# Depthwise convolution of a two-block transformer kernel: four channel tiles on GpSimd instead of three on GpSimd and one on VectorE

## The chip, the cores and the metric

The kernel runs on one core of a Trainium2 chip. The metric is the device time of one execution in microseconds (us), as the median of several runs; one further execution was taken with the hardware profiler. Engines are named as the profile names them: PE is TensorE (matmuls), PEld its weight loads, DVE is VectorE, ACT is ScalarE, POOL is GpSimd, SP issues the DMAs.

## The reference

Two transformer blocks run one after the other on 256 tokens of width 1024. The first has attention, a pooling mixer and a gated feed-forward layer. The second has a mixing layer with two branches, an output projection, and a layer of 16,384 small experts (PEER), which takes more than half of the time. The change lies in the mixing layer. Its first branch is the convolution branch, cut to what matters:

```
def conformer_conv(p_conv, w_dw, b_dw, ln_w, ln_b):
    a, b = split(p_conv, 2)
    y = a * sigmoid(b)                       # 256 tokens x 512 channels
    y = depthwise causal conv, 31 taps, + b_dw
    mu, var = mean and variance over the 512 channels
    return silu((y - mu) * rsqrt(var + eps) * ln_w + ln_b)
```

Its second branch is an RWKV-7 recurrence over the 256 tokens, computed in chunks of 64: Gram matrices of the keys, the inverse of a triangular matrix by repeated products (called Neumann in the kernel), then products that give a state for each chunk and the output. Both branches are joined and go through the output projection `w_out_2`.

## The kernel before, in words

Activations lie with channels on the 128 partitions and tokens along the free dimension. So the 512 convolution channels are four tiles of 128 x 256, and a tap is a shifted view of the padded input `cy` (four tiles of 286 columns, the first 30 zero) times one weight for each partition. The result is summed up in `co` (four tiles of 256). In the trace both are called arena, like nearly all working buffers, so operations are told apart by their line.

Every engine has its own list of instructions and runs it in order; semaphores (`wait_ge`, `then_inc`) set the order between engines. `own.after(x)` marks x on the engine's own semaphore and waits for it at once. Fixed orders that bear on the change:

- **DVE.** It multiplies the gated input into `cy` (L1091), starts the four tiles of `co` with tap 0 and the bias (L1095, semaphore `conv_begun`), masks the Gram matrices (L1115, source in PSUM), makes four starting matrices from SBUF operands (L1120, which release PE by `neu_start`), and then takes each product of the Neumann steps that needs a sum or a copy from PSUM (L1131, L1133, L1136; 24 in all). After each of these 24 the helper `conv_taps(1)` puts in one of the 30 remaining taps of channel tile 3 (L1102), and `conv_taps(31)` after the loop does the rest. Then come eight operations on SBUF operands (L1141 and L1142, in turn), two copies of PE's product m1 (L1146), and two copies of its product w1 (L1149), for the second of which PE waits, too.
- **POOL.** It subtracts to make low parts of weights (L1378) until the input projection has ended, waits for three of the four tiles to be begun, and does taps 1 to 30 of channel tiles 0 to 2: for each tap one product of all three tiles into `tap_product` (L1407, the weight broadcast along the tokens) and one addition to `co` (L1408), each with a wait for itself. At the end it posts `conv_out`. Its next work belongs to the query projection `w_q`, later on.
- **PE.** It does the Gram products (L1673), the Neumann products (L1690, with transposes at L1688), m1 (L1697), its transpose (L1702), w1 (L1708), then waits for the copies of w1 and does m2 (L1714), the chunk products (L1723, L1731, L1732), and then waits for the convolution:

```
pe.wait_ge(S("conv_out"), 1)            # POOL: tiles 0 to 2
pe.wait_ge(S("conv_begun"), 34)         # DVE: tile 3, 4 starts + 30 taps
for f in range(4):
    m = pe.matmul(bank[1][:, 0:TOK], ones, co[:, f], start=f == 0, stop=f == 3)
m.then_inc(S("ln_mean"), 1)
```

  This last matmul (L1740) sums the channels for the mean. Behind it in PE's list stand the state products (L1746), the sum of squares (L1750), the output of the recurrence (L1758, L1771 to L1774), its group norm (L1778, L1783) and the output projection (L1420 to L1422).
- **ACT.** It copies the other Neumann products (L686), m1's transpose (L691) and m2 (L695), squares the centred `co` (L699), and so on in the order of the steps above.

Of the kernel before, what the change touches and what calls it, by code (L numbers as in the profile page):

```python
# [23 lines left out]
ALU = mybir.AluOpType  # L24
AX = mybir.AxisListType.X

P = 128
TOK = 256
# [140 lines left out]
def build(nc, ins, out):  # L169
    with ExitStack() as ctx:  # L170
# [33 lines left out]
        def V(name, n=1, at=0):  # L204
            return vec[:, COL[name] + at:COL[name] + at + n]
# [5 lines left out]
        def C(name, n=None):  # L211
            a = CAT[name] - KEPT
            return arena[:, a:a + (n or dict(CONSTS)[name])]
# [16 lines left out]
        def tiles(ap, n, w=TOK):  # L230
            return ap.rearrange("p (n t) -> p n t", n=n, t=w)
# [35 lines left out]
        B = Arena(PAST)  # L267
# [14 lines left out]
        cy = tiles(B(4 * 286), 4, 286)  # L282
        co = tiles(B(4 * TOK), 4)
# [4 lines left out]
        zt, bt, kt_, vt = (tiles(B(2 * 512), 2, 512) for _ in range(4))  # L288
        lora_sb = B(1024)
        rstd2 = B(TOK)  # L290
        tap_product = tiles(B(3 * TOK), 3)

        def unit():
            return U(2048).rearrange("p (b h s) -> p b h s", b=4, h=4)
# [79 lines left out]
        S = sem  # L374
# [445 lines left out]
        def _(dve):  # L820
            own = Chain(dve, S("dve_step"))
# [272 lines left out]
            for f in range(4):  # L1094
                dve.tensor_scalar(co[:, f], cy[:, f, 0:256], V("conv_dw_w_2", 1, 31 * f), V("conv_dw_b_2", 1, f), ALU.mult, ALU.add)\  # L1095
                   .then_inc(S("conv_begun"), 1)
            taps = iter(range(1, 31))

            def conv_taps(count):
                for _, tap in zip(range(count), taps):  # L1100
                    dve.wait_ge(S("conv_begun"), 3 + tap)
                    dve.scalar_tensor_tensor(co[:, 3], cy[:, 3, tap:tap + 256], V("conv_dw_w_2", 1, 31 * 3 + tap), co[:, 3], ALU.mult, ALU.add)\  # L1102
                       .then_inc(S("conv_begun"), 1)


            def mask(name):
                return C(name).rearrange("p (a s) -> p a s", a=1).broadcast_to([P, 4, 128])
# [15 lines left out]
            for s, step in enumerate(NEUMANN):  # L1123
                for b in range(4):
                    for k, (lhs, rhs, dst, how) in enumerate(step):
                        if how == "act":
                            continue
                        dve.wait_ge(S("neu_prod"), PROD[s, b, k])
                        src = bank[2 * b + k][:, :].rearrange("p (h s) -> p h s", h=4)
                        if how == "copy":  # L1130
                            dve.tensor_copy(MAT[dst][:, b], src).then_inc(S("neu_dve"), 1)  # L1131
                        elif how == "eye":
                            dve.tensor_tensor(MAT[dst][:, b], src, ident.rearrange("p (a s) -> p a s", a=1).broadcast_to([P, 4, 128]), ALU.add)\  # L1133
                               .then_inc(S("neu_dve"), 1)
                        else:
                            dve.tensor_tensor(MAT[dst][:, b], src, MAT[rhs][:, b], ALU.add).then_inc(S("neu_dve"), 1)  # L1136
                        conv_taps(1)
            conv_taps(31)

            for f in range(4):  # L1140
                own.after(dve.scalar_tensor_tensor(bon[:, f], bon[:, f], V("rwkv_gn_b_2", 1, f), gg[:, f], ALU.add, ALU.mult))  # L1141
# [228 lines left out]
        @block.gpsimd  # L1370
        def _(pool):
            own = Chain(pool, S("pool_step"))

            def lo_part(b, i=0):

                pool.wait_ge(hi_ready, b + 1 + RING * i)
                pool.wait_ge(chunk_used, b - RING + 1 + RING * i)
                pool.tensor_tensor(w_lo[:, b % RING], raw[:, b % RING], w_hi[:, b % RING].bitcast(F32), ALU.subtract)\  # L1378
                    .then_inc(lo_ready, 1)


            pool.wait_ge(S("tile_taken"), 16)
            pool.wait_ge(S("consts_landed"), 16)
            own.after(pool.tensor_tensor(pw1[:, :, 1:272], upool[:, :, 1:272], upool[:, :, 0:271], ALU.add))
            own.after(pool.tensor_tensor(pw2[:, 1:4, 3:272], pw1[:, 1:4, 3:272], pw1[:, 1:4, 1:270], ALU.add))
            own.after(pool.tensor_tensor(pw1[:, 2:4, 7:272], pw2[:, 2:4, 7:272], pw2[:, 2:4, 3:268], ALU.add))
            own.after(pool.tensor_tensor(pw2[:, 3:4, 15:272], pw1[:, 3:4, 15:272], pw1[:, 3:4, 7:264], ALU.add))
            ic = C("inv_count").rearrange("p (g t) -> p g t", g=4)
            for g, w in enumerate((pw1, pw2, pw1, pw2)):
                own.mark(pool.tensor_tensor(w[:, g, 16:272], w[:, g, 16:272], ic[:, g], ALU.mult))  # L1390
            own.wait()
            for g, w in enumerate((pw1, pw2, pw1, pw2)):
                own.mark(pool.tensor_tensor(w[:, g, 16:272], w[:, g, 16:272], upool[:, g, 16:272], ALU.subtract))
            own.wait()
            pool.sem_inc(S("pooled"), 1)

            pool.wait_ge(lo_ready, MIX + AHEAD)
            with pool.Fori(0, 5) as i:
                for p in range(RING):
                    lo_part(MIX + p + AHEAD, i)  # L1400
            for p in range(20, 22):
                lo_part(MIX + p + AHEAD)

            pool.wait_ge(S("conv_begun"), 3)
            weight = V("conv_dw_w_2", 4 * 31).rearrange("p (f k) -> p f k", f=4)
            for tap in range(1, 31):
                own.after(pool.tensor_tensor(tap_product, cy[:, 0:3, tap:tap + 256], weight[:, 0:3, tap:tap + 1].broadcast_to([P, 3, TOK]), ALU.mult))  # L1407
                own.after(pool.tensor_tensor(co[:, 0:3], co[:, 0:3], tap_product, ALU.add))  # L1408
            pool.sem_inc(S("conv_out"), 1)

            pool.wait_ge(lo_ready, W_Q + AHEAD)
            with pool.Fori(0, (16 + POOL_SPLITS) // RING) as i:
                for p in range(RING):
                    lo_part(W_Q + p + AHEAD, i)
# [3 lines left out]
        def _(pe):  # L1418
# [26 lines left out]
            def modulation(count):  # L1445


                for _, n in zip(range(count), ada_steps):
                    pe.wait_ge(ada_landed[n % ADA_RING], 16 * (n // ADA_RING + 1))
                    k, g = n % KT, n // KT  # L1450
                    if k == 0 and g >= 2:
                        pe.wait_ge(S("ada_read"), g - 1)
                    for e in range(2):
                        r = slice(64 * (k % 2) + 32 * e, 64 * (k % 2) + 32 * e + 32)
                        m = pe.matmul(bank[6 + g % 2][r, :], c_wide[:, k, 0:32], ada_raw[:, n % ADA_RING, e * 512:e * 512 + 512],  # L1455
                                      start=k < 2, stop=k >= KT - 2)
                    m.then_inc(S("ada_used"), 1)
                    if k == 3 and g:
                        modulation_turn(g - 1)
# [208 lines left out]
            for n, ((l, r), _) in enumerate(GRAM):  # L1668
                for b in range(4):
                    if n >= 2:  # L1670
                        pe.wait_ge(S("gram_masked"), 4 * (n - 2) + b + 1)
                    for k in range(4):
                        m = pe.matmul(bank[2 * b + n % 2][:, k * P:k * P + P], fm(feat[l], b, k), fm(feat[r], b, k), start=True, stop=True)  # L1673
                    m.then_inc(S("gram"), 1)
            pe.wait_ge(S("neu_start"), 1)
            for s, step in enumerate(NEUMANN):
                for b in range(4):
# [6 lines left out]
                    for k, (lhs, rhs, dst, how) in enumerate(step):  # L1684
# [6 lines left out]
                        m.then_inc(S("neu_prod"), 1)  # L1691

            pe.wait_ge(S("neu_act"), sum(h == "act" for s_ in NEUMANN for *_, h in s_) * 4)
            for t in range(2):
                for h in range(8):
# [39 lines left out]
            pe.wait_ge(S("w1"), 2)  # L1735

            pe.wait_ge(S("conv_out"), 1)
            pe.wait_ge(S("conv_begun"), 34)
            for f in range(4):
                m = pe.matmul(bank[1][:, 0:TOK], ones, co[:, f], start=f == 0, stop=f == 3)  # L1740
            m.then_inc(S("ln_mean"), 1)
# [230 lines left out]
```

## Time and profile before

| | us |
|---|---|
| median of 3 runs | 1688.21 (1687.31 to 1688.25) |
| profiled execution, its device time | 1687.09 |
| its span, first to last instruction | 1685.0 |
| PE busy | 1518.0 (90%) |
| DVE busy | 1092.5 (65%) |
| ACT busy | 791.2 (47%) |
| POOL busy | 299.6 (18%) |

The times of day below are us from the start of the span. Busy time is an average over stages with different limits: most of the span is the two projection and expert stages in which PE is nearly always busy. The convolution lies between 586 and 717 us. A group of rows says for instructions of one line how many there are and how long one takes; a timeline row gives start, duration, engine, line, shapes, and in brackets the idle time before it and what ended it. The time that an instruction on POOL or DVE shows includes what it waits for the memory.

### The profile page before, as it was taken

The page shows a single profiled execution, that of the slowest core. Times are in us where ns is not written, and L with a number is a line of the kernel's source. Part 1 is how long each engine was busy: PE and PEld are TensorE (multiplying, and loading weights), DVE is VectorE, ACT ScalarE, POOL GpSimd, SP SyncE. Part 2 cuts the span into 40 slices and gives each one's busy share as a digit, 9 for nine tenths or more (in the row PEclk, how much of TensorE's full clock was granted, in tenths as well). Part 3 has the DMA queues.
Part 4 walks back from the last instruction along what each step waited for, and adds up shares of the span by engine and source line. Part 5 has one row for each costly group of instructions (what it writes and reads, how often), then busy time and mean ns, then how long its engine had stood idle before and what let it go on. Part 6 is the DMA issues. An engine that isn't in the chain of part 4 may idle for free.

```text
span 1685.0 us, 30214 instructions
## 1 busy us (share of the span) xinstructions
PE 1518.0 (90%) x10762; PEld 1377.5 (82%) x10762; DVE 1092.5 (65%) x1794; ACT 791.2 (47%) x1464; POOL 299.6 (18%) x150
## 2 busy tenths in 40 slices
PE   5986888999969769778999999888888999999997
PEld 5982267999969769758999999888888888888886
DVE  5446236666669768654997486777777655555554
ACT  5550124656646413034444455555555554545453
POOL 0300000000007699401788400000000000000000
PEclk9997998999979879689999999999999999999999
DMA  6555853455534400005555553333333655555552
GB/s 241 183 196 201 263 168 114 160 180 184 180 125 147 136 1 1 1 1 176 162 176 185 182 187 124 113 113 114 113 113 115 223 191 195 192 194 190 196 189 73
DMA packets 68345, 252.60 MB, mean 150 GB/s; under 512 B 7584, under 2 KB 7840, under 8 KB 67488
## 3 DMA queue, kind: packets, MB, share of 16 engines
q1 hardware_dynamic: 67104, 245.40, 44.3%
q10 hardware_dynamic: 1152, 5.98, 0.9%
q8 instruction: 61, 1.00, 0.2%
q14 instruction: 28, 0.23, 0.0%
HBM read 249.25 MB, written 2.10 MB: 149 GB/s over the span
## 4 chain that ended last, share of the span: by engine, by line
PE 65%; DVE 16%; ACT 9%; issue 6%; DMA 3%; SPq 0%; DVEq 0%; ACTq 0%
PE bank L1855 21%; PE bank L1420 13%; PE bank L1421 12%; PE bank L1422 12%; DVE xres L1286 5%; ACT xres L761 4%; ACT w_hi L462 4%; DMA arena<-in_ada 3%; DVE arena L1102 2%; PE bank L1690 1%; PE bank L1455 1%; DVE arena L886 1%; DVE arena L1115 1%; DVE arena L1028 1%; DVE arena L1029 0%
## 5 line engine op out<-in xcount | busy, mean ns | idle before, releaser
L1420 PE MATMUL bank<-x_hi,w_hi 128*128 128x256 f32 x2128 | 622.4, 292 | 29.0 <-DVE x_lo L862 8.4
L831 DVE TENSOR_TENSOR w_lo<-raw,w_hi 128x1024 fp32r<-128x1024 f32 x342 | 420.9, 1231 | 309.5 <-ACT w_hi L462 305.9
L1421 PE MATMUL bank<-x_lo,w_hi 128*128 128x256 f32 x2128 | 610.0, 287 | 0.0
L1422 PE MATMUL bank<-x_hi,w_lo 128*128 128x256 f32 x2128 | 609.5, 286 | 0.0
L462 ACT ACTIVATE w_hi<-raw 128x1024 fp32r<-128x1024 f32 x416 | 437.9, 1053 | 208.7 <-PE bank L1855 167.5
L1420 PEld LDWEIGHTS bank<-x_hi,w_hi 128*128 128x128 f32 x2128 | 415.4, 195 | 33.4 <-issue 22.2
L1421 PEld LDWEIGHTS bank<-x_lo,w_hi 128*128 128x128 f32 x2128 | 416.4, 196 | 0.4
L1422 PEld LDWEIGHTS bank<-x_hi,w_lo 128*128 128x128 f32 x2128 | 415.8, 195 | 0.0
L1378 POOL TENSOR_TENSOR w_lo<-raw,w_hi 128x1024 fp32r<-128x1024 f32 x74 | 181.9, 2465 | 573.9 <-ACT w_hi L462 573.8
L1855 PE MATMUL bank<-w_hi,x_hi 128*128 128x512 f32 x508 | 156.6, 390 | 0.0
L1855 PE MATMUL bank<-w_lo,x_hi 128*128 128x512 f32 x508 | 156.5, 390 | 0.0
L1855 PE MATMUL bank<-w_hi,x_lo 128*128 128x512 f32 x508 | 156.5, 389 | 0.0
L761 ACT ACTIVATE xres<-xres,i0T 128x128 f32<-128x128 f32 x256 | 81.8, 390 | 128.1 <-DVE xres L1286 128.1
L1855 PEld LDWEIGHTS bank<-w_lo,x_hi 128*128 128x128 f32 x508 | 95.4, 188 | 19.8
L1855 PEld LDWEIGHTS bank<-w_hi,x_hi 128*128 128x128 f32 x508 | 95.4, 188 | 19.8
L1855 PEld LDWEIGHTS bank<-w_hi,x_lo 128*128 128x128 f32 x508 | 95.4, 188 | 19.6
L1821 PE MATMUL bank<-xres 128*128 128x128 f32 x512 | 73.6, 287 | 36.0 <-ACT xres L761 36.0
L1821 PEld LDWEIGHTS bank<-xres 128*128 128x128 f32 x512 | 62.1, 191 | 47.7 <-ACT xres L761 47.7
L755 ACT ACTIVATE arena<-bank 128x256 f32<-128x256 f32 (+32 forms) x123 | 39.6, 322 | 89.0 <-PE bank L1422 89.0
L1286 DVE TENSOR_TENSOR xres<-kept,bank 128x1024 f32<-128x1024 f32 x64 | 77.6, 1213 | 0.0
L1690 PE MATMUL bank<-arena 128*128 128x128 f32 x448 | 54.3, 282 | 15.4 <-DVEq L1122 12.5
L1690 PEld LDWEIGHTS bank<-arena 128*128 128x128 f32 x448 | 52.5, 197 | 16.8 <-DVEq L1122 12.7
(300 smaller groups left out, 1678.7 us busy)
## 6 DMA issues: line engine op xcount, KB each, us to landing
raw<-in_u SPq DMA_DIRECT2D x128, 512.0 KB, 3.5
raw<-in_v SPq DMA_DIRECT2D x128, 512.0 KB, 3.5
raw<-in_w_in SPq DMA_DIRECT2D x54, 512.0 KB, 3.5
arena<-in_ada SPq DMA_DIRECT2D x48, 512.0 KB, 4.4
raw<-in_w_up SPq DMA_DIRECT2D x44, 512.0 KB, 3.5
raw<-in_w_down SPq DMA_DIRECT2D x22, 512.0 KB, 3.5
raw<-in_w_out SPq DMA_DIRECT2D x16, 512.0 KB, 3.5
raw<-in_w_q SPq DMA_DIRECT2D x16, 512.0 KB, 3.5
```

What stands on the lines that cost most here:

```text
L462: act.activation(w_hi[:, s], raw[:, s], ACT.Copy).then_inc(hi_ready, 1)
L755: m = act.activation(h_chunk(n)[:, built // 4:], by_four(b[:, built:TOK]), ACT.Gelu)
L761: m = act.activation(hot[:, g % 2, 0, k], hot[:, g % 2, 0, k], ACT.Copy, scale=gT[:, 4 * g + k:4 * g + k + 1])
L831: dve.tensor_tensor(w_lo[:, s], raw[:, s], w_hi[:, s].bitcast(F32), ALU.subtract).then_inc(lo_ready, 1)
L1286: dve.tensor_tensor(hot[:, g % 2], iota.rearrange("p (c k s) -> p c k s", c=1, k=1).broadcast_to([P, 2, 4, 128]), e, ALU.is_equal)\
L1378: pool.tensor_tensor(w_lo[:, b % RING], raw[:, b % RING], w_hi[:, b % RING].bitcast(F32), ALU.subtract)\
L1420: pe.matmul(o, w, xh, start=start, stop=False, skip_group_check=True)
L1421: pe.matmul(o, w, xl, start=False, stop=False, skip_group_check=True)
L1422: return pe.matmul(o, wl, xh, start=False, stop=stop_, skip_group_check=True)
L1690: m = pe.matmul(o, MAT[lhs][:, b, u], MAT[rhs][:, b, u], start=True, stop=True)
L1821: m = pe.matmul(bank[6 + g % 2][:, k * P:k * P + P], hot[:, g % 2, 0, k], hot[:, g % 2, 1, k], start=True, stop=True)
L1855: m = pe.matmul(bank[4 + 2 * a + half][:, :], left, right[:, s, half * 512:half * 512 + 512], start=begins, stop=ends, skip_group_check=True)
```

## The change

The product buffer on POOL grows from three to four tiles, so that each of POOL's 30 products and 30 additions covers 1024 columns instead of 768. The helper `conv_taps`, its 24 calls in the Neumann loop and the final call are taken out of DVE's list, so that DVE issues 30 instructions fewer. POOL waits for all four starts instead of three, and PE no longer waits for the taps on DVE. `tap_product` is the last buffer of its arena, and nothing else moves.

```
-        tap_product = tiles(B(3 * TOK), 3)
+        tap_product = tiles(B(4 * TOK), 4)
...
-            taps = iter(range(1, 31))
-
-            def conv_taps(count):
-                for _, tap in zip(range(count), taps):
-                    dve.wait_ge(S("conv_begun"), 3 + tap)
-                    dve.scalar_tensor_tensor(co[:, 3], cy[:, 3, tap:tap + 256], V("conv_dw_w_2", 1, 31 * 3 + tap), co[:, 3], ALU.mult, ALU.add)\
-                       .then_inc(S("conv_begun"), 1)
...
-                        conv_taps(1)
-            conv_taps(31)
...
-            pool.wait_ge(S("conv_begun"), 3)
+            pool.wait_ge(S("conv_begun"), 4)
...
-                own.after(pool.tensor_tensor(tap_product, cy[:, 0:3, tap:tap + 256], weight[:, 0:3, tap:tap + 1].broadcast_to([P, 3, TOK]), ALU.mult))
-                own.after(pool.tensor_tensor(co[:, 0:3], co[:, 0:3], tap_product, ALU.add))
+                own.after(pool.tensor_tensor(tap_product, cy[:, :, tap:tap + 256], weight[:, :, tap:tap + 1].broadcast_to([P, 4, TOK]), ALU.mult))
+                own.after(pool.tensor_tensor(co[:, :], co[:, :], tap_product, ALU.add))
...
             pe.wait_ge(S("conv_out"), 1)
-            pe.wait_ge(S("conv_begun"), 34)
```

## Rows read from the trace of the kernel before

**Rows 1.** The page: its span, and the chain that ended last, by engine.
```profile
span 1685.0 us, 30214 instructions
...
PE 65%; DVE 16%; ACT 9%; issue 6%; DMA 3%; SPq 0%; DVEq 0%; ACTq 0%
```

**Rows 2.** Timeline of PE around the convolution's end.
```profile
685.37 4.20 PE L1708 MATMUL bank<-arena 128*128 128x64 f32 x32
697.43 7.09 PE L1714 MATMUL bank<-arena 128*128 128x64 f32 x32 [7.86 <-DVE arena L1149]
...
712.58 3.78 PE L1740 MATMUL bank<-arena,kept 128*128 128x256 f32 x8
```

**Rows 3.** Timeline of POOL, 585 to 700 us: start, duration, line, shapes.
```profile
587.37 1.57 POOL L1407 TENSOR_TENSOR arena<-arena,vec 128x768 f32<-128x768 f32 x1 [1.02 <-DVE arena L1095]
...
590.90 1.47 POOL L1407 TENSOR_TENSOR arena<-arena,vec 128x768 f32<-128x768 f32 x1
592.45 1.81 POOL L1408 TENSOR_TENSOR arena<-arena 128x768 f32<-128x768 f32 x1
594.34 1.47 POOL L1407 TENSOR_TENSOR arena<-arena,vec 128x768 f32<-128x768 f32 x1
...
611.52 1.80 POOL L1407 TENSOR_TENSOR arena<-arena,vec 128x768 f32<-128x768 f32 x1
...
644.17 1.53 POOL L1407 TENSOR_TENSOR arena<-arena,vec 128x768 f32<-128x768 f32 x1
...
647.74 1.54 POOL L1407 TENSOR_TENSOR arena<-arena,vec 128x768 f32<-128x768 f32 x1
...
692.00 1.86 POOL L1408 TENSOR_TENSOR arena<-arena 128x768 f32<-128x768 f32 x1
```

**Rows 4.** Groups of POOL's instructions: busy, mean ns of one, idle before.
```profile
L1408 POOL TENSOR_TENSOR arena<-arena 128x768 f32<-128x768 f32 x30 | 56.0, 1868 | 2.4
L1407 POOL TENSOR_TENSOR arena<-arena,vec 128x768 f32<-128x768 f32 x30 | 45.8, 1528 | 3.3 <-DVE arena L1095 1.0
```

**Rows 5.** POOL's line L1378, 860 to 900 us: ns min/median/max, first and last start.
```profile
L1378 POOL TENSOR_TENSOR w_lo<-raw,w_hi x15: 2402/2407/2414, 858.4 to 898.7; 128x1024 fp32r<-128x1024 f32 x15
```

**Rows 6.** Timeline of POOL, 60 to 125 us, in the first block's pooling mixer.
```profile
67.91 2.00 POOL L1384 TENSOR_TENSOR arena<-arena 128x1084 f32<-128x1084 f32 x1 [67.46 <-ACT arena L516]
...
74.47 0.74 POOL L1387 TENSOR_TENSOR arena<-arena 128x257 f32<-128x257 f32 x1
```

**Rows 7.** Timeline of DVE, 585 to 715 us.
```profile
586.23 1.38 DVE L1095 TENSOR_SCALAR arena<-arena,vec 128x256 f32<-128x256 f32 x4 [0.15 <-DVE arena L1091]
...
610.58 7.37 DVE L1120 TENSOR_TENSOR arena<-arena,kept 128x512 f32<-128x512 f32 x4
...
674.99 12.11 DVE L1102 SCALAR_TENSOR_TENSOR arena<-arena,vec 128x256 f32<-128x256 f32 x7
687.03 1.68 DVE L1141 SCALAR_TENSOR_TENSOR arena<-arena,vec 128x256 f32<-128x256 f32 x1
688.75 1.78 DVE L1142 TENSOR_SCALAR arena<-arena,vec 128x256 f32<-128x256 f32 x1
...
694.44 0.35 DVE L1142 TENSOR_SCALAR arena<-arena,vec 128x256 f32<-128x256 f32 x1
...
696.69 1.28 DVE L1149 COPY arena<-bank 128x512 f32<-128x512 f32 x2
...
713.42 0.29 DVE L1166 COPY arena<-arena 128x256 f32<-128x256 f32 x1
```

**Rows 8.** Stretches of PE: us, busy (instructions), granted clock, DMA share, GB/s.
```profile
716.00:717.00 1.00, 1.00 (x15) 0.51 0.00 0
717.00:718.00 1.00, 0.27 (x8) 1.00 0.00 0
```

**Rows 9.** Stretches of all engines: PE, PEld, DVE, ACT, POOL busy, clock, DMA.
```profile
616.00:618.00 2.00, 0.00 (x0) 0.00 (x0) 1.95 (x2) 0.00 (x0) 1.92 (x2) 0.50 0.00 0
...
621.00:622.00 1.00, 1.00 (x9) 1.00 (x9) 0.00 (x0) 0.27 (x1) 0.92 (x2) 0.80 0.00 0
```

## The prediction

> **What bounds the kernel now.** I read the page first: its chain of waits runs 65% on PE and 16% on DVE, and nothing of it on POOL [rows 1]. So POOL's convolution is hidden today, and the question is by how much. The timelines of PE and POOL answer that. POOL ends its last addition at 692.00 + 1.86 = 693.9 [rows 3]; PE starts the matmul that reads the convolution (L1740) at 712.6 [rows 2]. The reader should see that this matmul starts with no idle time noted before it: PE is busy with m2 and the chunk products until then, so the convolution is ready 712.6 - 693.9 = 18.7 us early. What delays PE in this stretch is DVE: PE stands 7.9 us before m2 (L1714) until DVE has copied w1 (L1149) [rows 2]. DVE is late there because after the last Neumann product it does seven taps in one row (12.1 us from 675.0) and then L1141 and L1142 [rows 7].
>
> The timelines of DVE and POOL, side by side, show how the two share the memory. L1142 takes 1.78 us while POOL works and 0.35 us after POOL has ended [rows 7]. An operation of DVE with only SBUF operands, beside a working POOL, ends about when POOL's current instruction ends: DVE waits for it, and POOL loses little. A pair of POOL (product and addition) takes 594.34 - 590.90 = 3.44 us with no tap beside it and 647.74 - 644.17 = 3.57 us with taps beside it [rows 3]. DVE operations with a PSUM source don't show this.
>
> **The change part by part.**
>
> *POOL's 30 pairs at 1024 columns.* The trace of before has no addition or product of this kernel's convolution at 1024 columns, so I bound both. Undisturbed, the addition takes 1.81 us and the product 1.47 us at 768 columns [rows 3]. Upper end, in proportion to the columns: 1.81 x 4/3 = 2.41 and 1.47 x 4/3 = 1.96. Lower end, with a fixed part: the two rows of the pooling mixer give (2.00 - 0.74) / (1084 - 257) = 1.52 ns a column, and so a fixed part of 0.74 - 257 x 0.00152 = 0.35 us; then the addition is 0.35 + 1.46 x 4/3 = 2.30 and the product 0.35 + 1.12 x 4/3 = 1.84 [rows 3, 6]. The nearest row for the addition is POOL's own two-input operation at 1024 columns: 2.40 to 2.41 us, 15 times [rows 5]. It lies on the proportional end, so I take 2.39 for the addition, and 1.94 for the product, which has the same number of columns and today costs 0.81 of the addition. Between two instructions lie 0.08 us (592.45 - 590.90 - 1.47) [rows 3], twice in a pair. A pair is 2.39 + 1.94 + 0.16 = 4.49 us (bounds 4.30 and 4.53), where it was 3.44.
>
> *POOL's start.* It now waits for the fourth start of `co`, which ends at 586.23 + 1.38 = 587.6 instead of 587.3 [rows 7]: start at 587.7, 0.3 us later.
>
> *What DVE still does to POOL.* Today the 30 pairs run from 587.4 to 693.9, 106.5 us, where 30 x 3.44 = 103.2; the other 3.3 us are DVE's. Of these, the four operations of L1120 stretch four POOL instructions by 1.80 - 1.47 = 0.33 each, 1.3 in all [rows 3, 7]; the rest, 2.0 us, belongs to the taps and to the first of L1141 and L1142. The taps go. L1120 stays (1.3), and now all eight of L1141 and L1142 fall beside POOL, 0.13 / 2 = 0.07 each, 0.5. So 1.8 us in the changed kernel, bounds 0 (POOL undisturbed) and 3.3 (as today).
>
> *Sum for POOL.* 587.7 + 30 x 4.49 + 1.8 = 724.2. With 0.1 us for the semaphore and the wait (POOL's first product starts that long after L1095 ends, 587.37 against 587.3 [rows 3, 7]), PE can start L1740 at 724.3.
>
> *DVE and PE without the taps.* The seven taps behind the Neumann loop (12.1 us) go. But L1120, L1141 and L1142 wait for POOL instructions that are longer now. Eight operations take one POOL instruction each, on average 4.49 / 2 + 0.07 = 2.31 us; with a partial first wait and 0.4 us for the last itself that is 1.2 + 7 x 2.31 + 0.4 = 17.8 us, where they take 8.5 now: from 687.0 to 696.7, less two copies of 0.6 us that lie ahead of L1149 [rows 7]. L1120's four, 7.4 us now [rows 7], take three full waits of 2.0 and become about 3 x 0.5 = 1.5 us longer, and PE's Neumann products start that much later. DVE's copy of w1 therefore comes 12.1 - (17.8 - 8.5) - 1.5 = 1.3 us earlier, and up to 3 us more where PE no longer waits for single DVE results between the products. PE reaches its wait for the convolution at 708 to 712 instead of 712.4. This gain is real and is worth nothing, because PE then stands until 724.3. It is also the cover of every error in this paragraph: DVE would have to be over 12 us later than I have it before it counts.
>
> *What is late next.* Everything behind L1740 on PE, DVE and ACT (mean, squares, output of the recurrence, output projection, experts) follows from it in the same order as before. DVE's copy L1166 at 713.4 [rows 7] waits for at most one POOL instruction and is done before 724. So the rest moves as a block by 724.3 - 712.6 = 11.7 us, and no later stage has slack to give it back: the chain behind is PE and DVE work. DMAs for the next weights are issued by ring position and have been issued long before.
>
> *The two waits and the buffer.* The removed wait of PE for 34 has been met at about 687 and costs nothing now. One kilobyte more of SBUF for each partition costs no time.
>
> *The clock.* PE is granted half of its clock (1.2 of 2.4 GHz) when L1740 starts and full clock from 717.0, 4.4 us later [rows 2, 8]. After an idle stretch it was the same or better: it stood idle at half clock before 618.1 and had full clock from about 621.4, 3.4 us later (0.80 granted between 621 and 622) [rows 9]. So the longer idle stretch before L1740 takes nothing more than -0.5 to +1 us; I take 0.
>
> *Sum.* 1687.1 + 11.7 = 1698.8 us against the profiled execution. That one lies 1.1 us under the median of the runs, so on their scale it is 1699.9; I say 1699.5.
>
> The trace shows POOL's product, with a broadcast weight, cheaper than its addition, 1.47 against 1.81 us [rows 3]. The Trainium skill, page "GPSIMD Engine Reference", section "Elementwise — side-by-side cycle accounting", has no such difference: a two-input tensor operation costs 4497 ns at 2048 columns. An estimate from that page is 2.25 us for each instruction here, a pair of 4.66 and a time of 1705. The trace disagrees for the product (1.47 us, where that price gives 1.69 at 768 columns) and for the addition (1.81), in opposite directions; 1705 lies between the forecast and rival (b) below.
>
> **The rivals.**
> (a) *POOL keeps up: the fourth tile is nearly free.* If an instruction costs as a column in the pooling mixer does, 2.00 / 1084 = 1.84 ns [rows 6], both instructions take 1.89 us, a pair 3.94, and POOL ends at 587.7 + 118.2 + 1.8 = 707.7. Then PE's own arrival at about 708.5 decides, the removed taps show their worth, and the time is 1688.2 - 4.1 = 1684. The point from which it turns is a pair of (712.4 - 1.8 - 587.7) / 30 = 4.10 us. For it: that one row. Against it: the addition has 2.36 ns a column today, and the 15 rows at 1024 columns have 2.35 [rows 3, 5].
> (b) *The product loses its advantage at four tiles* and costs what the two-input operation at 1024 columns costs, 2.40 [rows 5]. A pair is 4.95, POOL ends at 738.0, and the time is 1713.7. For it: nothing shows why the product is cheaper. Against it: all 30 products are [rows 4].
> (c) *PE's clock comes back later* after the longer wait. If it took twice the 4.4 us, PE would lose another 2.2 us: 1702. Against it is the start at 618 [rows 9].
> (d) *The 18.7 us cover is enough*, no change. It needs a pair of 4.0 to 4.2 us, a fifth more than 3.44 for a third more columns, and then POOL ends within 3 us of PE's arrival as it is today: 1688. For and against it stands what stands for and against (a).
>
> **How the numbers follow.** Forecast 0.83: pairs between 4.30 and 4.53 put POOL's end 5.7 us earlier to 1.2 later than 4.49 does, and DVE's share of 0 to 3.3 instead of 1.8 and the clock add about -2 and +2. That gives 1693 to 1703; as the proportional end is the likelier one I hold 1694 to 1703. Rival (a) 0.04, (d) 0.04, (b) 0.03, (c) 0.03 and a remainder of 0.03 just over the line. No change means within 0.2%, 3.4 us, about what a measurement of this kernel can tell. Slower holds the forecast, (b), (c) and the remainder, 0.92; same is (d), 0.04; faster is (a), 0.04.
>
> **What would show it.** In the changed profile: POOL's additions at about 2.39 us and its products at 1.94, at 1024 columns, 30 each; POOL's last addition ending near 724; L1740 starting right behind it with an idle time of 12 to 16 us before it, put down to POOL; L1714 starting 1 to 4 us earlier than 697.4; L1141 and L1142 eight times at up to 2.3 us; the stretch from L1740 to the end as long as before, 1685.0 - 712.6 = 972.4 us. The prediction is wrong if POOL's pair is under 4.1 us, if PE arrives at L1740 later than POOL ends, or if the stretch behind L1740 has another length.

## The result, and the profile after

The changed kernel is slower: 1701.82 us median of 5 runs (1699.12 to 1708.95) against 1688.21 (1685.74 to 1689.08), a ratio of 1.0094, with its 95% interval in brackets: [1.0072, 1.0117]. The prediction said 1699.5, in a range up to 1703. Direction and cause hold; the size came out larger. By the ratio the time is 1688.2 x 1.0094 = 1704.1, 1 us above the upper end of the range. The parts of the profiles show two errors in the sum that nearly cancel, and that a scatter between executions had been left out.

The page of the changed kernel, its span and the chain by engine. POOL is on the chain now with 8%, where before it had no share [rows 1].

```profile
span 1707.1 us, 30183 instructions
...
PE 64%; DVE 12%; ACT 8%; POOL 8%; issue 6%; DMA 2%; ACTq 0%; DVEq 0%; SPq 0%; POOLq 0%
```

The timeline of PE around the convolution's end. L1704 is m2, L1729 the matmul of the mean [rows 2].

```profile
692.43 3.79 PE L1698 MATMUL bank<-arena 128*128 128x64 f32 x32
701.92 7.09 PE L1704 MATMUL bank<-arena 128*128 128x64 f32 x32 [5.71 <-DVE arena L1139]
...
733.34 3.75 PE L1729 MATMUL bank<-arena,kept 128*128 128x256 f32 x8 [16.19 <-POOLq L1399]
```

The reader is to see the new wait: 16.2 us, ended by POOL, where L1740 had none. The timeline of POOL, and its groups [rows 3, 4]:

```profile
599.44 1.90 POOL L1397 TENSOR_TENSOR arena<-arena,vec 128x1024 f32<-128x1024 f32 x1 [1.33 <-DVE arena L1095]
...
603.85 1.90 POOL L1397 TENSOR_TENSOR arena<-arena,vec 128x1024 f32<-128x1024 f32 x1
605.83 2.36 POOL L1398 TENSOR_TENSOR arena<-arena 128x1024 f32<-128x1024 f32 x1
608.26 1.90 POOL L1397 TENSOR_TENSOR arena<-arena,vec 128x1024 f32<-128x1024 f32 x1
...
730.80 2.34 POOL L1398 TENSOR_TENSOR arena<-arena 128x1024 f32<-128x1024 f32 x1
```
```profile
L1398 POOL TENSOR_TENSOR arena<-arena 128x1024 f32<-128x1024 f32 x30 | 71.2, 2372 | 2.4
L1397 POOL TENSOR_TENSOR arena<-arena,vec 128x1024 f32<-128x1024 f32 x30 | 57.9, 1931 | 3.6 <-DVE arena L1095 1.3
```

A pair takes 608.26 - 603.85 = 4.41 us. POOL's first product starts at 599.4, 12 us later than before, though nothing ahead of it was changed but the wait for the fourth start (1.33 us of idle time instead of 1.02). So a comparison of times of day misleads, and I cut each profile at two points into three parts: the **head**, up to POOL's first product; the **middle**, from there to the matmul of the mean; and the **tail**, from there to the end of the span.

| profile | head | POOL's run | middle | tail | middle + tail |
|---|---|---|---|---|---|
| before | 587.4 | 106.5 | 125.2 | 972.4 | 1097.6 |
| changed | 599.4 | 133.7 | 133.9 | 973.8 | 1107.7 |
| changed, again (e1) | 596.0 | 133.8 | 134.0 | 975.3 | 1109.3 |
| changed, third (f2) | 587.8 | 133.7 | 133.9 | 975.3 | 1109.2 |
| before, again (e4) | 589.3 | 106.5 | 125.2 | 972.5 | 1097.7 |
| before, third (f3) | 591.2 | 106.5 | 123.5 | 970.7 | 1094.2 |

Middle and tail together are +10.0, +11.6 and +11.6 us against the first row; against the last row, which is 3.4 us shorter, they are 3.4 us more. The head scatters from one execution to the next. Of the 12 us in it, 11.3 have arisen when ACT loads its table at L476 (271.9 instead of 260.6), behind the stage in which the 48 modulation loads are multiplied. The next two lines are PE's stretch 140 to 260 us, first of the kernel before, then of the changed one: PE busy (instructions), granted clock, DMA share, GB/s.

```profile
140.00:260.00 120.00, 94.96 (x527) 0.91 0.63 206
```
```profile
140.00:260.00 120.00, 97.95 (x479) 0.79 0.58 193
```

The same code had a granted clock of 0.91 in one execution and 0.79 in the other, and got through fewer instructions. Over the fourteen profiles of this document the clock of this stretch runs from 0.79 to 0.93, and the longest heads go with the lowest clocks (0.84 with 594.4 in e3), though not strictly: f3 and e1 both have 0.87, with heads of 591.2 and 596.0.

DVE in the changed kernel, timeline [rows 7]: L1112 is the former L1120, L1131 and L1132 are the former L1141 and L1142, L1156 is the former L1166.

```profile
622.33 9.40 DVE L1112 TENSOR_TENSOR arena<-arena,kept 128x512 f32<-128x512 f32 x4
...
682.59 0.69 DVE L1128 TENSOR_TENSOR arena<-bank,arena 128x512 f32<-128x512 f32 x1 [0.20 <-PE bank L1680]
683.20 1.55 DVE L1131 SCALAR_TENSOR_TENSOR arena<-arena,vec 128x256 f32<-128x256 f32 x1
684.79 1.87 DVE L1132 TENSOR_SCALAR arena<-arena,vec 128x256 f32<-128x256 f32 x1
686.59 2.64 DVE L1131 SCALAR_TENSOR_TENSOR arena<-arena,vec 128x256 f32<-128x256 f32 x1
...
717.91 2.20 DVE L1156 COPY arena<-arena 128x256 f32<-128x256 f32 x1
```

After the first, each of the eight operations lasts about as long as a POOL instruction. Last, PE's granted clock in the changed kernel [rows 8]; columns as there.

```profile
740.00:742.00 2.00, 2.00 (x14) 0.50 0.00 0
742.00:744.00 2.00, 2.00 (x36) 0.90 0.00 0
```

Full clock is back at about 742.4, 9 us after the matmul of the mean, where it was 4.4 us before.

### The profile page after: what moved, and what is told of

The parts are those of the page before. It is cut to its first block, busy times and chain, and to the rows that moved or that the text cites. A ratio compares the mean times of both kernels' runs of the same rounds, so it can differ in the third digit from the quotient of the medians.

```text
span 1707.1 us, 30183 instructions
## 1 busy us (share of the span) xinstructions
PE 1527.0 (89%) x10762; PEld 1381.6 (81%) x10762; DVE 1067.1 (63%) x1764; ACT 791.6 (46%) x1464; POOL 326.5 (19%) x150
## 4 chain that ended last, share of the span: by engine, by line
PE 64%; DVE 12%; ACT 8%; POOL 8%; issue 6%; DMA 2%; ACTq 0%; DVEq 0%; SPq 0%; POOLq 0%
PE bank L1844 20%; PE bank L1410 13%; PE bank L1411 12%; PE bank L1412 12%; DVE xres L1276 4%; POOL arena L1398 4%; ACT xres L761 3%; POOL arena L1397 3%; ACT w_hi L462 3%; PE bank L1445 2%; DMA arena<-in_ada 2%; DVE arena L886 1%; DVE arena L1028 1%; DVE arena L1029 0%; PE bank L1795 0%
## 5 line engine op out<-in xcount | busy, mean ns | idle before, releaser
L1398 POOL TENSOR_TENSOR arena<-arena 128x1024 f32<-128x1024 f32 x30 | 71.2, 2372 | 2.4
L1445 PE MATMUL bank<-arena 128*32 128x512 f32 x192 | 54.2, 783 | 14.0 <-DMA arena<-in_ada 12.4
```

The costliest lines, as they stand in the source:

```text
L1398: own.after(pool.tensor_tensor(co[:, :], co[:, :], tap_product, ALU.add))
```

## The experiments

Theory A: POOL's end sets the matmul of the mean, and that wait with its clock is the whole loss. Theory B: the shorter instruction list of DVE slows the head. Later came C (PE's shorter list slows the head), D (some 3 us are lost ahead of the convolution whatever POOL takes; from f1 on: by chance of the execution or the build) and G (any edit moves the head). Ratios are to the kernel before on the same chip.

**e1, the changed kernel again, and e4, the kernel before again.** No edit.

> The changed kernel once more. Theory A (POOL's end sets L1740, and what the changed kernel loses ahead of the convolution is chance of one execution): POOL's pairs again 4.41 us, the matmul of the mean 134 us after POOL's first product (125.2 before), and the stretch ahead of the convolution somewhere between 587 and 599 us; time +9 to +13. Theory B (taking 30 instructions out of DVE's list slows the modulation stage, ahead of the convolution): POOL starts again near 599, and the time is +18 to +22 in the profiled execution.

> The kernel before once more, for a second profile of its stages. Theory A: time within 0.2% of before; POOL starts anywhere from 587 to 599 us, as the modulation stage comes out in this execution. Theory B: POOL starts at 587 again, since nothing was taken out of DVE's list.

e1: ratio 1.0092 [1.0070, 1.0114], head 596.0, middle 134.0. The matmul of the mean starts at 730.0, and full clock is back 12 us later, as PE's granted clock in e1 shows:

```profile
742.00:744.00 2.00, 1.65 (x47) 0.90 0.00 0
```

e4: 1.0001 [0.9984, 1.0019], head 589.3. The kernel before itself ran from 1682.8 to 1695.0 us in 17 executions beside them, so a scatter of this size is not the changed kernel's own.

**e2, the DVE half alone.**

```
-            (taps of tile 3 on DVE: L1097 to L1103, L1137, L1138)
-            pe.wait_ge(S("conv_begun"), 34)
+            pe.wait_ge(S("conv_begun"), 4)
```

> Only the DVE half: the 30 taps of channel tile 3 are taken off DVE and nobody does them (tile 3 keeps tap 0 alone, that part is left out); POOL does three tiles as before. Theory A: POOL's pair 3.44 us, POOL ends near 692, PE arrives at the matmul of the mean 3 to 5 us earlier than before and finds the convolution done; time -3 to -5 us (1684). Theory B: the same gain, but POOL starts near 595 to 599; time +3 to +8.

Ratio 0.9927 [0.9909, 0.9945], -12.3 us, some three times what theory A gave. Timeline of PE, the matmul of the mean:

```profile
701.39 3.78 PE L1730 MATMUL bank<-arena,kept 128*128 128x256 f32 x8
```

POOL's first product was at 589.8, so the middle is 111.6 instead of 125.2: DVE's taps had cost this stage 13.6 us. The head is as before and the time fell, where theory B had it rise, so theory B falls; e3, with DVE's list as long as before and a head of 594.4, says the same.

**e3, the POOL half alone.**

```
(to the changed kernel; the taps come back on DVE, with this one line altered)
+        tap_twice = B(TOK)
-  dve.scalar_tensor_tensor(co[:, 3], cy[:, 3, tap:tap + 256], V(...), co[:, 3], ALU.mult, ALU.add)
+  dve.scalar_tensor_tensor(tap_twice, cy[:, 3, tap:tap + 256], V(...), tap_twice if tap > 1 else cy[:, 3, 0:256], ALU.mult, ALU.add)
```

> Only the POOL half: POOL does four tiles, and DVE still does 30 taps of tile 3, into a scratch tile that nobody reads, so DVE's list is as long as before. Theory A: pairs of 4.41 without taps beside them and about 4.54 with them, POOL ends 136 to 138 us after its first product, time +11 to +14. Theory B: the same, with POOL starting at 587; the time then has no more than the +11 that POOL itself costs.

Ratio 1.0139 [1.0116, 1.0162], +23.5 us, double the expectation. Timeline of PE, then DVE's groups between 590 and 760 us, and last the taps' group in the kernel before:

```profile
727.75 7.09 PE L1715 MATMUL bank<-arena 128*128 128x64 f32 x32 [23.78 <-DVE arena L1150]
742.90 3.78 PE L1741 MATMUL bank<-arena,kept 128*128 128x256 f32 x8
```
```profile
L1103 DVE SCALAR_TENSOR_TENSOR arena<-arena,vec 128x256 f32<-128x256 f32 x30 | 52.4, 1746 | 0.2
...
L1143 DVE TENSOR_SCALAR arena<-arena,vec 128x256 f32<-128x256 f32 x4 | 9.2, 2312 | 0.1
L1142 DVE SCALAR_TENSOR_TENSOR arena<-arena,vec 128x256 f32<-128x256 f32 x4 | 8.7, 2168 | 0.0
```
```profile
L1102 DVE SCALAR_TENSOR_TENSOR arena<-arena,vec 128x256 f32<-128x256 f32 x30 | 41.6, 1388 | 0.2
```

POOL ended at 730.2, but PE waited 23.8 us for DVE's copy of w1 instead and came to the mean at 742.9. The taps, waiting for longer POOL instructions, rose from 1.39 us in the kernel before to 1.75 each, and all of DVE's list behind them moved. Both halves are then measured by their middles: POOL's half alone costs 148.5 - 125.2 = 23.3 us through DVE, and taking off the taps gives back 14.6 of it, until POOL's own end stops the gain at 133.9.

**e7, the changed kernel with 26 taps on POOL.**

```
-            for tap in range(1, 31):
+            for tap in range(1, 27):
```

> The changed kernel with 26 of POOL's 30 taps; taps 27 to 30 are left out. Theory A: POOL's run is 4 x 4.41 = 17.6 us shorter and ends 116 us after its first product; PE arrives at 117.7 and does not wait; full clock comes back about 4.4 us after the matmul of the mean instead of 9 to 12, so the stretch behind it is 972.4 instead of 973.8 to 975.3; against the changed kernel -17 to -19 us, against the kernel before -7 (ratio 0.996). Theory D (about 3 us of the changed kernel's loss lie ahead of the convolution whatever POOL takes): -4 against the kernel before, and POOL's first product after 592.

POOL's run is 116.2, the middle 117.7, the tail 972.7: every part as theory A has it. PE starts the mean without a wait:

```profile
707.80 3.78 PE L1729 MATMUL bank<-arena,kept 128*128 128x256 f32 x8
```

PE's granted clock there:

```profile
712.00:713.00 1.00, 0.63 (x12) 0.72 0.00 0
```

So POOL's end is the wait of 16.2 us, and without it full clock is back 4.8 us after the matmul of the mean, nearly as in the kernel before. The median is less clean: 0.9982 [0.9970, 0.9994], -3 us, near the -4 of theory D, where middle and tail give -7.3; but POOL's first product came at 590.1, not after 592 as theory D has it.

**e8, PE kept busy during the wait.**

```
+            for _ in range(30):
+                pe.matmul(bank[1][:, 0:TOK], ones, kept[:, 0:TOK], start=True, stop=True)
             pe.wait_ge(S("conv_out"), 1)
```

> The changed kernel with 30 more matmuls of constants (128 x 256) in PE's list in front of its wait for the convolution, into a PSUM bank that the matmul of the mean begins anew. Theory A with the clock term: PE is at full clock when POOL ends, the eight matmuls of the mean and the squares take 1.9 us each instead of 3.75 and 3 to 3.75, and the stretch behind the mean falls from 973.8 to 975.3 to 970 to 972; against the changed kernel -3 to -5 us, against the kernel before +6 to +8. Rival (the clock after the wait costs nothing): as the changed kernel, +10 to +15.

Timeline of PE, then its clock in the stretch:

```profile
723.05 1.99 PE L1731 MATMUL bank<-arena,kept 128*128 128x256 f32 x8 [1.50 <-POOLq L1399]
```
```profile
718.00:723.00 5.00, 3.55 (x17) 1.00 0.00 0
```

Middle 133.9 as in the changed kernel, tail 970.4 instead of 973.8 to 975.3: the clock is worth 3.4 to 5 us behind the wait. The other profiles bear it out: the tail is 970.4 to 970.7 us where PE has full clock at the matmul of the mean (e8, f3), 972.4 to 972.9 where full clock comes 4 to 5 us later (before, e2, e3, e4, e6, e7, f4), 973.8 where it comes at 9 us (changed), and 975.3 where it comes at 12 us (e1, f1, f2). e5, whose clock was full at the mean and fell again for some time behind it, lies between with 972.0. The median, 1.0056 [1.0043, 1.0069] or +9.4 us, lies between the expectation and the rival's and does not decide; the changed kernel did not run on the same chip.

**f1, PE's second wait put back; f2 and f3, both kernels again; f4, a neutral edit.**

```
f1 (to the changed kernel)
             pe.wait_ge(S("conv_out"), 1)
+            pe.wait_ge(S("conv_begun"), 4)
f4 (to the kernel before)
+            for _ in range(20):
+                dve.wait_ge(S("phi_prod"), 4)
             dve.wait_ge(S("ln_mean"), 1)
```

> The changed kernel with PE's second wait put back (for 4 of conv_begun, long met), so that PE's list is as long as before. The parts behind POOL's first product cost +10 to +12.9 us against the kernel before in the profiles so far (8.7 before the mean, 1.4 to 2.9 or 0 behind it); the medians show +13 to +16. Theory C (the 3 us more come of PE's shorter list, ahead of the convolution): +10 to +11, POOL's first product at 587 to 590. Theory D (it is chance of the modulation stage, or of each build): as the changed kernel beside it, within 3 us.

> The changed kernel a third time, beside the others of this set. All theories: 133.9 us from POOL's first product to the matmul of the mean. Theory C: POOL's first product after 592, +13 to +16 in the median. Theory D: anywhere from 587 to 600 in the profile, median +10 to +16.

> The kernel before, as an own build, beside the others. All theories: 125.2 us to the matmul of the mean and 972.4 us behind it; median within 0.2% of the kernel before.

> The kernel before with 20 waits more in DVE's list, all long met, where DVE waits for the mean anyway: no work is changed. Theory C and chance: within 0.2% of the kernel before, 125.2 and 972.4 us. Theory G (each edit of the program moves the time of the modulation stage, whatever it edits): +2 to +4 us in the median, POOL's first product after 590.

f1 1.0051 [1.0033, 1.0069]; f2 1.0061 [1.0042, 1.0079], so +10.3 us; f3 0.9994 [0.9980, 1.0008]; f4 0.9996 [0.9982, 1.0010]. f1 does not differ from f2, and the excess that C was to explain is in neither; f4 does nothing. So C and G fall, and of D chance is left. f2 has the head of the kernel before and the whole loss in middle and tail. Its PE timeline:

```profile
721.67 3.75 PE L1729 MATMUL bank<-arena,kept 128*128 128x256 f32 x8 [16.21 <-POOLq L1399]
```

f3 shows that the kernel before has two forms of this stage: there PE had full clock when it came to the mean (1.99 us for the eight matmuls instead of 3.78), and middle and tail were 3.4 us shorter than in the first profile.

```profile
714.70 1.99 PE L1740 MATMUL bank<-arena,kept 128*128 128x256 f32 x8
```

**e5, DVE's eight operations later; e6, the same with the fourth tile shared.** e5 is an edit of the kernel before, e6 of the changed kernel.

```
e5, e6: moved from behind conv_taps(31) to the wait for y_mean
             for f in range(4):
                 own.after(dve.scalar_tensor_tensor(bon[:, f], bon[:, f], V("rwkv_gn_b_2", 1, f), gg[:, f], ALU.add, ALU.mult))
                 own.mark(dve.tensor_scalar(gg[:, f], gg[:, f], V("rwkv_gn_w_2", 1, f), None, ALU.mult))
+            own.wait()
e6 on POOL, with DVE doing taps 9 to 30 of tile 3
+                n = 4 if tap < 9 else 3      # both operations on the first n tiles
+                if tap == 8:
+                    pool.sem_inc(S("conv_lead"), 1)
```

> The kernel before with one move: the eight operations L1141 and L1142 stand later in DVE's list, ahead of the wait for y_mean, where DVE stands idle 13.5 us. POOL and taps as before. Theory A (in the kernel before DVE's copy of w1 sets this stage, POOL has 18.7 us to spare): PE's 7.9 us wait before m2 goes, the matmul of the mean starts about 117.3 us after POOL's first product instead of 125.2, the stretch behind it stays 972.4 us; time -7 to -8 us (ratio 0.9955). Rival (PE is held by something else in that stage, or DVE's late operations now delay the output): between -3 and +1 us.

> The same move, and the fourth tile shared: POOL does taps 1 to 8 of all four tiles first, and DVE does taps 9 to 30 of tile 3 in the slots of the Neumann loop. Theory A: POOL's run is 8 pairs of 4.41 and 22 of 3.55 us, about 115 us in all, so it ends 115 us after its first product; PE arrives about there; the matmul of the mean starts at 115 to 117.5 us; time -8 to -10 us. Rival (a fourth tile on POOL costs more than its pair, by what happens ahead of the convolution or by the clock): -4 to 0.

e5: 0.9961 [0.9946, 0.9976]; e6: 0.9961 [0.9948, 0.9974]. Both are 6.6 us faster than the kernel before, and so beat both kernels; in e6 PE waits for POOL again:

```profile
702.17 3.75 PE L1743 MATMUL bank<-arena,kept 128*128 128x256 f32 x8 [4.93 <-POOLq L1412]
```

e6's median is a little less than expected, but not by this wait: its middle, 114.0 us, is shorter than the 115 to 117.5 expected. With nothing of the fourth tile on POOL, e5 is as good. In e5 the wait before m2 is gone, as expected, and in e6, too, and both profiles show more than that (first e5's m2, then e6's):

```profile
697.57 3.74 PE L1714 MATMUL bank<-arena 128*128 128x64 f32 x32
```
```profile
688.78 3.74 PE L1717 MATMUL bank<-arena 128*128 128x64 f32 x32
```

m2 took 3.74 us instead of 7.09: PE came to it without a pause and had full clock (1.00 granted from 697 to 706 in e5, from 688 to 697 in e6). From m2 to the mean e5's PE took 8.4 us instead of 15.2, and its middle was 110.4 us (-14.8). The medians do not show that much, in e5 least of all. As e6's profile has the same short m2, it is not the chance of one execution; why the medians show less stays open.

## Why the prediction was right or wrong

The mechanism was right. Two steps of the sum failed, the product's price and "I take 0" for the clock, with opposite signs, and the range had no term for the scatter of the head.

**Right.** The bound named is the bound: POOL becomes late, PE waits for it, and everything behind moves. That is shown by e7 (take four taps away, the wait goes) and by the new wait itself. The addition was put at 2.39 us and measured 2.36 undisturbed (2.37 in the mean), DVE's share in POOL's run at 1.8 and measured 133.7 - 30 x 4.41 = 1.4, L1120's longer waits at +1.5 and measured 9.4 - 7.4 = +2.0, the eight operations at 17.8 and measured 16.9 (683.2 to 700.0). Rivals (a) and (d) needed a pair of 4.1 or 4.2 us at most and fell with 4.41; (b) fell, the product kept its advantage (1.90).

**Mis-sized: the product.** I put it near the proportional end, 1.94 us; it measured 1.90, nearer to the end with a fixed part (1.84). With the addition's 0.03 that makes the pair 4.41 instead of 4.49, 2.4 us over 30 pairs. POOL's run was 2.8 us shorter than I had it (133.7 instead of 136.5), and the middle grew by 8.7 us instead of 11.4 (the other 0.3 of the 11.7 is POOL's later start, which lies in the head).

**Wrong: "I take 0" for the clock, and "the rest moves as a block".** I reasoned from the start at 618, where the clock came back in 3.4 us after an idle stretch [rows 9]. Behind the wait for POOL it took 9 us in the profile above and 12 in e1, and the tail grew by 1.4 to 2.9 us. Rival (c), with 0.03, was this mechanism, and its 2.2 us are the size that was measured. e8, and the tails of all profiles beside it, show it from the other side. What differs from the start at 618 is what follows: there PE was busy without a gap, here 3.75 us of matmuls are followed by small products and a pause. That this is the reason was not tried.

**Missing: the scatter of the head.** The two errors leave +10.0 to +11.6 us for middle and tail against 11.4 forecast. That this comes so near is luck: the errors happened to have opposite signs. f2's ratio gives +10.3, but the first result and e1 showed 2 to 6 us more than middle and tail, by medians or by ratios. That is not the change's work as far as it could be traced: but for the wait for the fourth start the code ahead of POOL's first product does the same work, the head ran from 587.4 to 599.4 us in the profiles of both kernels and their variants (595.5 in e5, with three tiles; 587.8 to 590.1 in f1, f2, e7 and e8, with four), and lists made longer or shorter moved nothing. Nor does the excess outlast averaging. The three ratios of the changed kernel and that of f1 give +15.9, +15.6, +10.3 and +8.6, in the mean +12.6, which would be 1700.8 and inside the range; and in the mean of their four profiles middle and tail are 12.0 us longer than in the four of the kernel before (f4 counted with it). What makes the head long in some executions stays open. I had called 0.2% what a measurement can tell; the kernel before alone ranges over 0.7% from run to run, and medians of five or six runs carry that.

**Wrong, without effect on the sum: the gain on DVE.** I had the copy of w1 1.3 us earlier, and up to 3 more. PE started m2 102.5 us after POOL's first product instead of 110.1, so 7.6 us earlier. Between the Neumann products DVE now waits for PE (0.2 to 1.1 us before most of its sums, see L1128 above), where it had been busy with taps, and its last sum was done 3.9 us earlier against POOL's first product, in spite of the 2 us that L1112 lost. PE reached its wait for the convolution 117.7 us after POOL's first product, 705.1 by the times of before, ahead of my 708 to 712. DVE's last sum in the kernel before:

```profile
674.39 0.68 DVE L1136 TENSOR_TENSOR arena<-bank,arena 128x512 f32<-128x512 f32 x1
```

As predicted it was worth nothing behind POOL; e2 shows it as worth 13.6 us where POOL is in time.

**Open.** e5 to e8 ran on one chip, and their ratios lie 3 to 4 us above what middle and tail of their profiles give against the kernel before, e5's nearly 9. It was not located. e4 and f3, the repeated profiles of the kernel before, are from two other chips, and on this one its median was 1687.3 us, where those gave 1691.3 and 1690.3. So it may more often have had a shorter form there, as in f3; no profile shows it.

## What to carry to other kernels

Before moving work to an engine that is off the chain, compare its slack (18.7 us here) with the added columns times the price of a column on that engine: 30 x 1 us for the fourth tile was half as much again. The gain of the engine relieved is real only as far as the next arrival; here a better use was to leave the taps where they were and to move the eight operations that stood between the taps and PE's next input (e5, -6.6 us). And when a profile's times of day differ ahead of the edited place, cut it at events and compare the parts.

## What the runs showed of the hardware

- An operation of DVE with SBUF operands waits for the whole POOL instruction beside it, so a longer POOL instruction makes each of them longer: 256 columns took 0.35 to 0.48 us alone, 1.39 beside POOL at 768 columns (the taps), 1.75 (e3's taps) and up to 2.65 beside POOL at 1024. POOL loses 0.06 us by it (1.90 to 1.96), and 0.33 by an operation of 512 columns (1.90 to 2.23). Operations with a PSUM source were not held: 0.68 to 0.69 us for 512 columns beside POOL at either width. POOL's gain from the taps' going, 0.13 us a pair, was as small as that says.
- POOL's product with a broadcast weight is cheaper than an addition of two full tensors at both widths: 1.47 against 1.81 us at 768 columns, 1.90 against 2.36 at 1024. Going by these two widths, a column costs 1.7 and 2.1 ns, and some 0.2 us are fixed.
- The wait of PE for POOL cost more than its length: behind the 16.2 us the tail was 1.4 to 2.9 us longer, as full clock came back 9 to 12 us after the matmul of the mean instead of 4.4; with PE kept busy in the wait (e8) it was 2.0 us shorter than before.
- One stage of the same code need not run at one clock: the modulation products had 0.91 of PE's clock in one execution and 0.79 in another, which then were 11 us apart, and 0.84 to 0.93 in the twelve others.
